# Plain fp32 query chunks, a fifth weight buffer and a new order of loads and copies in a gated decoder layer on eight cores

## The diff under test

- `ORDER`: two Q chunks come straight after the fifth GLU chunk, and each later Q chunk and the first two gate chunks one place or more earlier. From place 20 on the order is as before. KV chunks stand at places 13, 15, 17, 19 and 20 to 27 (before: 11, 13, 15, 17, 19 and 21 to 27).
- Q chunks are no longer split. PE multiplies the raw chunk in plain fp32 with `xn` itself (`q_chunk`): 4 matmuls of 512 columns in place of 12 in fp32r.
- Five raw buffers from the first chunk; the sixth from chunk 31 as before. `prod` moves over `cache_kt` and `cache_rows`.
- The convolution sums move from chunks 6, 8, 10, 12, 13, 15, 17, 19 to 4, 5, 6, 8, 9, 10, 12, 14.
- The cache_k rows load at chunk 15, when all eight sums are made; their transposes move to chunks 23 to 26, and the cache_v rows leave at chunk 26.
- The copies ride with chunks 12 to 40 in place of 4 to 32.

```diff
-    ORDER += [(GLU, _n, 0)] + _between[_n - 5:_n - 4]
...
-    ORDER += [(KV, _j, 0)] + _between[_j + 3:_j + 4]
+ORDER += [(Q, 0, 0), (Q, 0, 1), (GLU, 5, 0), (Q, 1, 0), (GLU, 6, 0), (Q, 1, 1), (GLU, 7, 0), (Q, 2, 0), (KV, 0, 0), (Q, 2, 1)]
+ORDER += [(KV, 1, 0), (GATE, 0, 0), (KV, 2, 0), (GATE, 0, 1)]
+ORDER += [(KV, _j, 0) for _j in range(3, PAIRS * G)]
...
-CACHE_T_AT = [7, 8, 9, 10]
+CACHE_T_AT = [KV_AT[_j] for _j in range(7, 11)]
...
-COPY_AT = 4
-CONV_SUM_AT = [6, 8, 10, 12, 13, 15, 17, 19]
+COPY_AT = 12
+CONV_SUM_AT = [4, 5, 6, 8, 9, 10, 12, 14]
...
-RAW, HIGH, LOW = 4, 3, 2
-
-RAW_MORE = (25, 31)
+RAW, HIGH, LOW = 5, 3, 2
+
+RAW_MORE = (31,)
...
-    return ORDER[c][0] != GLU
+    return ORDER[c][0] not in (GLU, Q)
...
+        prod, at2 = place("prod", [P, OWN, CW], F32, KT0)
...
-                    sp.wait_ge(conv_sum, KT)
-                elif b == RAW + 1:
-
                     sp.wait_ge(chunk_done, KV_AT[(PAIRS - 1) * G] + 1)
...
+            def q_chunk(c, n, half):
+
+                b, fill, _ = RAW_BUFFER[c]
+                w = by_row(raw[b])
+                out, k0 = acc(Q, n)[0:ROWS, :], 4 * half
+                if half == 0:
+                    open_acc(Q, n)
+                pe.wait_ge(x_norm, 2 * KT)
+                pe.wait_ge(raw_full[b], 16 * fill)
+                for k in range(4):
+                    mm = pe.matmul(out, xn[:, 1, k0 + k, OWN_AT:OWN_AT + ROWS], w[:, k, :], start=half == 0 and k == 0,
+                                   stop=half == 1 and k == 3)
+                    if k == 1:
+                        amid(c)
+                mm.then_inc(chunk_done, 1)
...
+                if e == CONV_SUM_AT[-1] + 1:
+
+                    act.wait_ge(conv_sum, KT)
+                    load_cache(cache_k)
                 if e == 2:
-                    load_cache(cache_k)
```

More of the change, by code:

```diff
@@ L77 @@
 ORDER = [(GLU, n, 0) for n in range(5)]
-_between = [(Q, 0, 0), (Q, 0, 1), (Q, 1, 0), (Q, 1, 1), (Q, 2, 0), (Q, 2, 1), (GATE, 0, 0), (GATE, 0, 1)]
-for _n in range(5, KT):
-    ORDER += [(GLU, _n, 0)] + _between[_n - 5:_n - 4]
-for _j in range(PAIRS * G):
-    ORDER += [(KV, _j, 0)] + _between[_j + 3:_j + 4]
+ORDER += [(Q, 0, 0), (Q, 0, 1), (GLU, 5, 0), (Q, 1, 0), (GLU, 6, 0), (Q, 1, 1), (GLU, 7, 0), (Q, 2, 0), (KV, 0, 0), (Q, 2, 1)]
+ORDER += [(KV, 1, 0), (GATE, 0, 0), (KV, 2, 0), (GATE, 0, 1)]
+ORDER += [(KV, _j, 0) for _j in range(3, PAIRS * G)]
 ORDER += [(GATE, n, half) for n in range(1, 4) for half in range(2)]
@@ L94 @@
 KV_END = KV_AT[-1]
-SPLIT_INDEX = [sum(kind != GLU for kind, _, _ in ORDER[:c]) for c in range(CHUNKS)]
+SPLIT_INDEX = [sum(kind not in (GLU, Q) for kind, _, _ in ORDER[:c]) for c in range(CHUNKS)]
 ACC = {}
@@ L258, in build_step @@
         cache_kt, at = place("cache_kt", [P, PAIRS, S_ALL], F32, at)
+        prod, at2 = place("prod", [P, OWN, CW], F32, KT0)
         KC0 = at
         cache_rows, at = place("cache_rows", [P, G, AW], F32, at)
+        assert at2 <= at
         s_prob, at = place("s_prob", [HEADS, S_ALL + G], F32, at)
@@ L270, in build_step @@
         u, at = place("u", [P, KT, GLU_N], F32, at)
-        PROD0 = at
-        prod, at = place("prod", [P, OWN, CW], F32, at)
-        at = PROD0 + 2 * 4 * D
+        U_END = at
         s_prod, at = place("s_prod", [P, KT, CW], F32, at)
@@ L284, in build_step @@
         c_act, at2 = place("c_act", [P, KT, ROWS], F32, at2)
-        assert at2 <= PROD0
+        assert at2 <= U_END
         k_feat, at2 = place("k_feat", [P, 2, G, XC], F32, XN0)
@@ L290, in build_step @@
         assert at2 <= XN_END
-        raw[RAW], at2 = place("w_raw_products", [P, CHUNK], F32, PROD0)
-        raw[RAW + 1], at2 = place("w_raw_x_low", [P, CHUNK], F32, X0 + 4 * 2 * KT * XC)
+        raw[RAW], at2 = place("w_raw_x_low", [P, CHUNK], F32, X0 + 4 * 2 * KT * XC)
         RAW_END = at2
@@ L546, in _ @@
             x_own_high, x_own_low = (x[:, 1, :, OWN_AT:OWN_AT + ROWS] for x in (x_high, x_low))
-            operands = {Q: (x_own_high, x_own_low), CONV: (c_high, c_low), GATE: (x_own_high, x_own_low),
+            operands = {CONV: (c_high, c_low), GATE: (x_own_high, x_own_low),
                         ATTN: (attn_high, attn_low), MERGE: (m_high, m_low), FF1: (h_high, h_low), FF2: (hid_high, hid_low)}
+            def q_chunk(c, n, half):
[12 more added lines that the diff above has]
+                mm.then_inc(chunk_done, 1)
             def row_chunk(c, kind, n, half):
@@ L554, in row_chunk @@
                 rows_high, rows_low = operands[kind]
-                ready, value = {Q: (x_low_done, 2), CONV: (c_low_done, 1), GATE: (x_low_done, 2), ATTN: (attn_low_done, 1),
+                ready, value = {CONV: (c_low_done, 1), GATE: (x_low_done, 2), ATTN: (attn_low_done, 1),
                                 MERGE: (m_low_done, half + 1), FF1: (h_low_done, half + 1), FF2: (hid_low_done, n + 1)}[kind]
@@ L701, in _ @@
                     kv_chunk(c, n)
+                elif kind == Q:
+                    q_chunk(c, n, half)
                 else:
```

## The computation

```python
xn = rmsnorm(x, norm1_g)
q, k, v, glu, gates = split(xn @ w_in)          # 3 groups x 8 heads x 64, GLU 2 x 1024, gates 2 x 1024
q, k = rmsnorm(q, q_norm_g), rmsnorm(k, k_norm_g)
u = glu_a * sigmoid(glu_b)
a = dilated_attention(q, k, v, cache_k, cache_v) @ w_attn_out      # 3 groups, combined by their denominators
c = silu(layernorm(causal_dwconv(u, width=31))) @ w_conv_out
h = x + (sigmoid(g_a) * a + sigmoid(g_c) * c) @ w_o
y = h + square(relu(rmsnorm(h, norm2_g) @ w_ff1)) @ w_ff2
```

## Where the time went without the edit

| | us |
|---|---|
| median of 3 runs | 347.08 (343.34 to 348.96) |
| the profiled execution, whole | 344.17 |
| its span, slowest core | 342.1 |
| spans of the other cores | 336.5 to 341.3 |
| PE busy in the span | 307.8 |
| DVE busy | 253.2 |
| ACT busy | 201.6 |
| data moved by this core | 92.65 MB |

### Its profile

The page is one execution under the profiler, slowest core; times in us unless marked ns, Lnnn a source line. Parts: engine busy times, 40 slices in busy tenths (PEclk is TensorE's granted clock), DMA queues, the critical chain, the costliest instruction groups (busy, mean ns, idle before and its releaser), DMA issues.

```text
span 342.1 us, 4703 instructions; the slowest of 8 cores (336.5 to 342.1 us)
## 1 busy us (share of the span) xinstructions
PE 307.8 (90%) x1811; PEld 231.6 (68%) x1811; DVE 253.2 (74%) x235; ACT 201.6 (59%) x237; POOL 22.4 (7%) x32
## 2 busy tenths in 40 slices
PE   0897997499789699999999999999999999999986
PEld 0786975378578587999998767565556655555542
DVE  1565545599798999965446666899888988876675
ACT  3223512375347365554746868877589987767651
POOL 2000000112101600010220200000000000000000
PEclk9999999789989999999999999999999999999999
DMA  5999999989999996499999756999999999999971
GB/s 128 307 334 306 214 314 261 277 239 251 217 286 293 281 247 242 131 243 225 272 225 280 280 184 202 310 314 330 345 332 339 345 338 345 332 339 300 346 246 31
DMA packets 16479, 92.65 MB, mean 271 GB/s; under 512 B 2278, under 2 KB 4647, under 8 KB 6474
## 3 DMA queue, kind: packets, MB, share of 16 engines
q1 hardware_dynamic: 14844, 89.47, 85.8%
q10 hardware_dynamic: 1102, 1.76, 2.7%
q0 software_dynamic: 512, 1.13, 1.1%
HBM read 91.22 MB, written 8.06 MB: 290 GB/s over the span
## 4 chain that ended last, share of the span: by engine, by line
PE 39%; DMA 12%; DVE 5%; ACT 3%; issue 2%; DVEq 0%; ACTq 0%
DMA w_raw<-weights 9%; PE ps L573 7%; PE ps L568 7%; PE ps L569 7%; DVE w_low L931 4%; PE ps L536 4%; PE ps L537 4%; PE ps L541 4%; DMA w_raw_x_low<-weights 4%; ACT w_high L726 2%; PE ps L687 2%; PE ps L625 2%; PE ps L607 1%; PE ps L694 1%; PE ps L640 1%
## 5 line engine op out<-in xcount | busy, mean ns | idle before, releaser
L931 DVE TENSOR_TENSOR w_low<-w_raw,w_high 128x2048 fp32r<-128x2048 f32 x51 | 116.6, 2290 | 19.5 <-ACT w_high L726 17.7
L726 ACT ACTIVATE w_high<-w_raw 128x2048 fp32r<-128x2048 f32 x51 | 97.4, 1912 | 46.5 <-DMA w_raw<-weights 41.1
L536 PE MATMUL ps<-x_high,w_high 128*128 128x258 f32 x192 | 49.1, 292 | 1.1 <-ACT q_sq L748 0.6
L537 PE MATMUL ps<-x_low,w_high 128*128 128x258 f32 x192 | 47.3, 284 | 0.0
L521 PE MATMUL ps<-xn,w_raw 128*128 128x158 f32 x224 | 34.5, 314 | 6.9 <-ACT q_sq L748 5.0
L521 PEld LDWEIGHTS ps<-xn,w_raw 128*128 128x128 f32 x224 | 32.6, 199 | 8.6 <-issue 6.2
L536 PEld LDWEIGHTS ps<-x_high,w_high 128*128 128x128 f32 x192 | 36.5, 190 | 2.3 <-ACT q_sq L748 1.0
L537 PEld LDWEIGHTS ps<-x_low,w_high 128*128 128x128 f32 x192 | 36.4, 190 | 0.3
L730 ACT ACTIVATE rstd<-ps,stat 128x258 f32<-128x258 f32 x14 | 6.7, 477 | 40.5 <-PE ps L607 33.6
L541 PE MATMUL ps<-x_high,w_low 128*128 128x258 f32 x192 | 27.0, 283 | 0.0
L568 PE MATMUL ps<-w_high,h_high 128*65 128x512 f32 x64 | 25.5, 398 | 0.5 <-DVE h_low L935 0.5
(11 more groups left out here) (171 smaller groups left out, 465.6 us busy)
## 6 DMA issues: line engine op xcount, KB each, us to landing
w_raw<-weights SPq DMA_DIRECT2D x58, 1024.0 KB, 12.9
w_raw_products<-weights SPq DMA_DIRECT2D x9, 1024.0 KB, 10.0
w_raw_x_low<-weights SPq DMA_DIRECT2D x8, 1024.0 KB, 11.3
xn<-xt SPq DMA_DIRECT2D x4, 516.0 KB, 10.1
k_copy<-cache_k SPq DMA_DIRECT2D x8, 256.0 KB, 15.2
v_copy<-cache_v SPq DMA_DIRECT2D x8, 256.0 KB, 15.4
k_copy<-cache_k SPq DMA_DIRECT2D x4, 255.5 KB, 15.4
v_copy<-cache_v SPq DMA_DIRECT2D x4, 255.5 KB, 14.5
```

The source lines that it names most:

```text
L536: pe.matmul(out, w_high[:, k, tile, :], x_high[:, x_set, k, :], start=k == 0, stop=False)
L537: pe.matmul(out, w_high[:, k, tile, :], x_low[:, x_set, k, :], start=False, stop=False)
L726: act.activation(high[s % HIGH][:, :], raw[b][:, :], ACT.Copy).then_inc(high_done, 1)
L931: dve.tensor_tensor(low[s % LOW][:, :], raw[RAW_BUFFER[c][0]][:, :], high[s % HIGH][:, :].bitcast(F32), ALU.subtract).then_inc(low_done, 1)
```

## Measured

New time over old: 0.9907, so faster.

The changed kernel took 341.51 us (median of 7 runs, 340.7 to 342.29), the kernel before 343.91 beside it (7 runs, 342.9 to 348.96): a ratio of 0.9907 [0.9882, 0.9933], 0.9% faster.

What follows compares the result with a forecast made beforehand. Late weights bound the front, PE the middle, the weight queue the end. Chunk 43 landing 6.4 us earlier made the span 342.1 - 6.4 = 335.7, or 340.7 us against the median 347.08; own range 337 to 345, wider range 334 to 349.

Steps and rivals of the forecast that it cites:

- Q on PE: Front: Q starts at about 40.5, four plain fp32 matmuls take 3.55 us a chunk, loads arrive before PE needs them.
- DVE's stalls: Front: last sum ends near 96, PE stands some 4 us; stalls together about 9 us, chunk 21 ends near 130.
- The bound of no stall: Front: PE work of 80.4 us from 40.5 ends chunk 21 at 120.9 without a stall, a gain of 18.6 us.
- ACT's new waits: ACT stands for the sums from about 89 to 96, costing nothing; cache_v rows needed near 185 cost at worst 3 us.
- SP's wait at chunk 25: SP's wait of 8.1 us for `conv_sum` ahead of chunk 25, with all later loads behind it, is dropped.
- Chunk 31: Issued at 161.2 in place of 169.5, into a nearly empty queue, landing 5.9 us later at 167.1.
- the tail, by the queue: From chunk 31's landing the queue's loads and copies bring chunk 43 in at 225.8 in place of 232.2, gaining 6.4 us.
- The price of a pair: Tail: a load with its 256 KB copy, 1.311 MB, takes 4.9 us at the mean rate of 267 GB/s.
- rival 3: Copies cost the tail more than the front gave: at 6.4 us a pair the time is 354, 2% slower; chance 0.10.
- Rival 1: Copies hidden in the tail, front stalls less; buffer release limits, chunk 43 lands 11 us earlier: 336 us; chance 0.24.
- Rival 2: DVE's full queue from 44 to 100 holds the front 5 us longer; tail gain falls to 1.5: 345.6 us; chance 0.15.

Runs made afterwards that it cites:

- the last run above: Changed kernel, copies behind chunks 12 to 31, cache transposes at chunks 21 to 24, last convolution sum at chunk 16: mean span 327.6 us, kernel before 337.9.
- the split Q: Changed kernel with its Q chunks split again (fp32r, three products): spans of 348.8 to 351.0 us on cores 0, 1, 4 and 5.
- packed: Changed kernel with all 29 copies behind chunks 12 to 31, three each behind 27 to 30, two behind 31: 332.76 and 332.87 us, ratio 0.9733 to before.
- the last runs: Four runs on another chip: changed, packed, packed with earlier cache transposes, packed with last sum later; mean spans 335.1, 330.4, 330.3, 327.6 us, before 337.9.

## Afterwards

### Why the prediction was right, and where it failed

**Q on PE.** Two chunks of Q run from 41.19 to 48.05, 3.43 us each at a clock of 1.00; the prediction had 3.55, from 40.5 on. No wait for weights was left between 40 and 140 us. But the reason given shared the credit wrongly: the fifth buffer is worth nothing, and it is the eight copies that left the front (with them back, ACT waits 19.4 us for weights).

**DVE's stalls.** The last sum ends at 91.0 + 2.2 = 93.2 (forecast 96), the gap stands at the head mean near 95 as told (3.6 against 4), with a stretch at the lower clock behind it (forecast: 2 us). It lasts 3.60 us, from 94.25 to 97.85, where the same pieces at the full clock take 1.82 in the last run above (87.96 to 89.78, core 1): a cost of 1.8. Chunk 21 is done at 127.2 where 130 was forecast. The bound of no stall (120.9) was not reached; the gap is real, and the last run above removed it.

**ACT's new waits.** ACT did stand for the sums, from 88.3 to 93.3 (forecast 89 to 96), and PE's list has no wait for what stood behind it. ACT also stands for the cache_v rows, 4.2 us up to 190.4, a little over the 3 of the forecast; PE is busy 14.00 of 14 us in that window (186 to 200), and loading them earlier brought nothing, so it cost nothing that shows. SP's wait at chunk 25 is gone, as told.

**Chunk 31.** Issued at 158.5 (161.2), landed in 9.0 us and not in the quickest 5.9: 167.5 against 167.1, two misses of about 3 us that cancel by luck.

**The failed step: the tail, by the queue.** The prediction had "nine pairs up to chunk 40 take 44.1, the last small copy 0.4, chunks 41 to 43 9.3", and 4.9 for the cache_v rows and the rest: 58.7 us. It took 62.4. The changed kernel from the landing of chunk 31 to that of chunk 40, then to that of chunk 43:

```profile
167.50:219.50 52.00, 51.81 (x324) 37.30 (x323) 36.71 (x39) 35.54 (x42) 3.55 (x7) 1.00 0.98 257
219.50:229.90 10.40, 9.68 (x43) 4.85 (x42) 8.26 (x9) 6.30 (x5) 0.00 (x0) 1.00 0.99 319
```

The first part was summed at 49.4 us and took 52.0, the second at 9.3 and took 10.4. The price of a pair was the term in error: 1.311 MB at 257 GB/s are 5.1 us, not 4.9, which makes some 2 of the 2.6 us of the first part, and the stretch with the three bare chunks ran at 319 GB/s, not at 343. The mechanism was as described (a DMA share of 0.98 and 0.99 all the way), and the 6.4 us a pair that rival 3 needed were far off. But the gain was a small difference of two large terms, 13.8 us won and 11.5 given back, so an error of 3.7 in 58.7 took more than half of it: 2.3 us at chunk 43 in place of 6.4, near the lower end of the range given.

Against the sum stood the Trainium skill, HBM Reference, section Specifications (TRN2), with about 358 GB/s for each core of a pair. The trace disagrees for stretches with copies: 257 GB/s, or an estimated 257 x 1.573 / 1.311 = 308 if a copy counts for its reading and its writing. The measurement decides.

**The rivals.** Rival 1 had chunk 43 issued at 215 and landing at 221. The issue came true (213.9), the landing only where the copies were out of the way (223.6 and 221.9): its premise, copies hidden in a queue with free time, fails because the free time of 200 to 215 was that of the old order, and all of it was gone once the loads came earlier. Rival 2 did not happen, but the split Q shows how near it lay: DVE was full there, and 12 us were lost. Rival 3 fell.

### What to carry to other kernels

Transfers that nobody waits for belong where another engine sets the pace and the queue is idle; look for the stretch with the DMA share below 1 in the profile of the kernel as it will be, since an earlier front moves that stretch too. Moving them out of one stretch that the queue sets into another only moves the loss. When a forecast gain is what remains of two large terms, a small error in either is a large one in the gain, and the range has to say so.

### What was not expected of the hardware

- A busy queue is no measure of what it moves. At a share of 0.98 to 1.05 it moved 204 GB/s where three copies went behind each load (139 to 150, packed), 243 to 272 with one copy for each, and 328 to 347 with loads alone (256 to 277). Part of this may be the counting: if a copy's bytes are counted twice, as read and as written, the first figure becomes an estimated 291 and the stretch of 257 GB/s 308.
- The same load issued at the same 213.9 us landed 9.7 us later without the late copies and 16.0 us later with them: the backlog shows in the landing, not in the issue. On the chip of the last runs the changed kernel needed 12.7 to 13.7 us for this load, and 9.2 or 9.3 with the copies packed.
- With the packed copies in the kernel before, one core of each of the pairs 0 and 1, 2 and 3, 4 and 5, 6 and 7 was faster by 2.4 to 7.0 us than the other. Which one is not fixed: core 6 was faster than core 7 in this execution (334.7 and 339.8) and slower in another (338.3 and 332.9). The kernel before shows such differences too (0.8 to 4.3 in its profiled execution, 8.8 in one beside the experiments: 332.2 and 341.0), so the packed copies need not be the cause. Whether the two cores of a pair hinder each other was not tried.
